# First three norms of a two-layer trunk: where the residual is transposed and where the norm weights are applied

### Which function is being tuned?

```python
def rms_norm(x, gain):
    y = x * lax.rsqrt(jnp.mean(x * x, axis=-1, keepdims=True) + RMS_EPS)
    return y * gain

for layer in range(2):
    h = rms_norm(x, norm_mix[layer])
    proj = h @ w_in[layer]                    # 1024 x 5632: q/k/v of three mixers, merge gates
    ...                                       # attention, w_br, merge with sigmoid gates
    x = x + merged @ w_out[layer]
    h = rms_norm(x, norm_ffn[layer])
    x = x + (swiglu(h, ...) if layer == 0 else moe_swiglu(h, ...))
return rms_norm(x, norm_final)
```

### What was edited?

For n = 0, 1, 2 TensorE transposes `xs` itself. The weight comes as a per-partition column `gain_col` (128 x 3 x 8, laid out on the host) and is applied when the PSUM bank is read: ScalarE by `round_stream` (activation Copy with scale, 128x256 each, four per half), VectorE by `split_stream` (scalar_tensor_tensor, 128x256 each, four per half). `times_gain` goes for these three norms, and with it the load of the broadcast weight that came ahead of `ident` at the start. For n = 3 and the final norm it stays.

The transposes of a seam's first column half move into the last unit of the stage before (n = 1, 3: between the two token tiles of the last output unit; n = 2: ahead of the last quarter of the last down product), those of the second half into the first unit of the next stage (n = 0, 1, 2: between its token tiles). For n = 3 the second half stays after the last unit, behind the 6 filler matmuls. The last `act_transpose` of the dense channel mixer moves into the down product before the last. On ScalarE and VectorE some `static` unit splits change places with the evacuations.

```diff
@@ -311,8 +312,8 @@
                 sp.dma_start(xs[:, :, a], x[0].rearrange("(t p) c -> p t c", p=P)[:, :, a]).then_inc(s_x[ch], 16)
 
             load_x(0)
-            sp.dma_start(gain, row(norm_mix[0], D)).then_inc(s_gain0, 16)
             sp.dma_start(ident[:], c_ident).then_inc(s_ident, 16)
+            sp.dma_start(gain_col[:], gains_T).then_inc(s_gain0, 16)
 
             def fill(u, turn_value, parts):
 
...
@@ -515,14 +514,15 @@
 
             warm = w_hi[:, 0, 0:COL]
 
-            def transpose_stream(n, halves=(0, 1)):
-
-                for half in halves:
-                    if n == 3 and half:
-                        keep_warm(WARM_HALF, bank[4], warm)
-                    pe.wait_ge(s_xg, 4 * n + 2 * half + 2)
-                    transpose_act(norm_call(n), half, h_tok)
-                pe.wait_ge(s_trl, 4 * norm_call(n) + 2)
+            def transpose_stream(n, half):
+
+                if n == 0:
+                    pe.wait_ge(s_x[half], 16)
+                elif n < 3:
+                    pe.wait_ge(s_xs, xs_before(n) - 2 + 2 * half)
+                else:
+                    pe.wait_ge(s_xg, 2 * half + 2)
+                transpose_act(norm_call(n), half, xs if n < 3 else h_tok)
 
             def keep_warm(n, free, filled):
 
...
@@ -611,7 +611,9 @@
                 u = unit0(l)
                 if l == 0:
                     pe.wait_ge(s_ident, 16)
-                transpose_stream(2 * l, (0, 1) if l else (0,))
+                if l == 0:
+                    transpose_stream(0, 0)
+                pe.wait_ge(s_trl, 16 * l + 2)
                 if l == 0:
                     keep_warm(WARM_START, bank[7], t_hi[:, 0:2, :].rearrange("p k t -> p (k t)"))
                 for j in range(2 * IN_CG):
@@ -622,8 +624,8 @@
                         pe.wait_ge(s_evac, 2 * IN_CG * l + 2 * (cg - 2) + 2)
 
                     def between(t, k):
-                        if (l, j, t, k) == (0, 0, 0, 4):
-                            transpose_stream(0, (1,))
+                        if (j, t, k) == (0, 0, 4):
+                            transpose_stream(2 * l, 1)
                         if j >= ATT_SLOT:
                             attention_part(l, 2 * (j - ATT_SLOT) + t, k)
                         if (j, t, k) == (2 * IN_CG - 1, 0, 4):
...
@@ -673,12 +675,19 @@
 
                 square(u + U_OUT + 1, 0, out_bank[1], second_half)
                 pe.wait_ge(s_trl, 16 * l + 8 + 4)
-                for ch in range(2):
-                    square(u + U_OUT + 2 + ch, 1, out_bank[ch])
-
-            def gate_up(u, kh, par, tbs, l_hi, l_lo, ready):
+                square(u + U_OUT + 2, 1, out_bank[0])
+
+                def next_stream(t, k):
+                    if (t, k) == (0, 4):
+                        transpose_stream(2 * l + 1, 0)
+
+                square(u + U_OUT + 3, 1, out_bank[1], next_stream)
+
+            def gate_up(u, kh, par, tbs, l_hi, l_lo, ready, between=None):
                 pe.wait_ge(s_lo, ready)
...
@@ -719,24 +730,43 @@
                     down(u + 2, 1 - par, tbs, acc, done, uval + 3, first, False)
 
             mixer(0)
-            transpose_stream(1)
+            pe.wait_ge(s_trl, 4 * 3 + 2)
 
             def acc2(t, ch):
                 return bank[4 + 2 * ch + t]
 
             n = MIX_UNITS
             for g in range(3):
-                group(n, n, g % 2, TB, acc2, t_hi, t_lo, g, g, g == 1, (s_trl, 4 * 3 + 4) if g == 0 else None)
+                group(n, n, g % 2, TB, acc2, t_hi, t_lo, g, g, g == 1, (s_trl, 4 * 3 + 4) if g == 0 else None,
+                      (lambda: transpose_stream(1, 1)) if g == 0 else None)
                 n += 3 if g else 2
-            with pe.Fori(0, (DENSE_G - 3) // 2) as pair:
+            with pe.Fori(0, (DENSE_G - 5) // 2) as pair:
                 for q in range(2):
                     group(n + 3 * q, pair * RAW + (n + 3 * q), (3 + q) % 2, TB, acc2, t_hi, t_lo, pair * 2 + (3 + q), 1, False)
-            n += 3 * (DENSE_G - 3)
-            act_transpose((DENSE_G - 1) % 2, TB, DENSE_G)
-            down(n, (DENSE_G - 1) % 2, TB, acc2, DENSE_G, n + 1, False, True, halves=True)
+            n += 3 * (DENSE_G - 5)
+            group(n, n, (DENSE_G - 2) % 2, TB, acc2, t_hi, t_lo, DENSE_G - 2, 1, False)
+            n += 3
+            even, odd = (DENSE_G - 1) % 2, (DENSE_G - 2) % 2
+
+            def early_transpose(ch, t):
+                if (ch, t) == (1, 0):
+                    act_transpose(even, TB, DENSE_G)
+
+            def early_stream(ch, t):
+                if (ch, t) == (1, 1):
+                    transpose_stream(2, 0)
+
+            gate_up(n, 0, even, TB, t_hi, t_lo, n + 1)
+            act_transpose(odd, TB, DENSE_G - 1)
+            gate_up(n + 1, 1, even, TB, t_hi, t_lo, n + 2)
+            down(n + 2, odd, TB, acc2, DENSE_G - 1, n + 3, False, False, between=early_transpose)
+            n += 3
+            down(n, even, TB, acc2, DENSE_G, n + 1, False, True, halves=True, between=early_stream)
 
             mixer(1)
-            transpose_stream(3)
+            keep_warm(WARM_HALF, bank[4], warm)
+            transpose_stream(3, 1)
+            pe.wait_ge(s_trl, 4 * 7 + 2)
 
 
             pe.wait_ge(s_rw, 2)
...
@@ -869,6 +899,18 @@
 
                 act.wait_ge(s_var, n + 1)
                 act.activation(std[:], var[:], ACT.Sqrt).then_inc(s_std, 1)
+
+            def round_stream(n, half):
+                if n == 0 and half == 0:
+                    act.wait_ge(s_gain0, 16)
+                call = norm_call(n)
+                for b in (2 * half, 2 * half + 1):
+                    act.wait_ge(s_tr, 4 * call + b + 1)
+                    for k in range(2):
+                        kt = 2 * b + k
+                        last = act.activation(t_hi[:, kt, :], tr_bank(call, b)[:, k * T:(k + 1) * T], ACT.Copy,
+                                              scale=gain_col[:, n, kt:kt + 1])
+                    last.then_inc(s_trh, 1)
 
             def round_transposed(call, half):
...
@@ -961,14 +1003,21 @@
                     if j == U_OUT + 1:
                         round_transposed(4 * l + 2, 1)
                     if j == MIX_UNITS - 1:
+                        if l == 0:
+                            round_stream(1, 0)
+                        else:
+                            round_transposed(4 * l + 3, 0)
                         norm_squares(2 * l + 1, 0)
                         fetch_table(ACT.Sqrt)
                         if l == 0:
+                            norm_squares(1, 1)
+                            round_stream(1, 1)
+                            norm_root(1)
                             static(u + j + SPLIT)
-                        for half in range(2):
-                            round_transposed(4 * l + 3, half)
-                        norm_squares(2 * l + 1, 1)
-                        norm_root(2 * l + 1)
+                        else:
+                            round_transposed(4 * l + 3, 1)
+                            norm_squares(3, 1)
+                            norm_root(3)
                     else:
                         static(u + j + SPLIT)
...
@@ -1023,9 +1072,9 @@
                 n += 3
             round_act((DENSE_G - 1) % 2, TB, DENSE_G)
             static(n + SPLIT - 1)
+            round_stream(2, 0)
+            round_stream(2, 1)
             static(n + SPLIT)
-            for half in range(2):
-                round_transposed(4, half)
             mixer(1)
             act.wait_ge(s_logT, 1)
...
@@ -1161,13 +1210,16 @@
                                       t_hi[:, to, :].bitcast(F32).rearrange("p k t -> p (k t)"),
                                       ALU.subtract).then_inc(s_trl, 1)
 
-            def split_before_transposed(u, call, half):
-
-                if half:
-                    split_transposed(call, 0)
-                static(u)
-                if half:
-                    split_transposed(call, 1)
+            def split_stream(n, half):
+                call = norm_call(n)
+                for b in (2 * half, 2 * half + 1):
+                    dve.wait_ge(s_trh, 4 * call + b + 1)
+                    for k in range(2):
+                        kt = 2 * b + k
+                        last = dve.scalar_tensor_tensor(out=t_lo[:, kt, :], in0=tr_bank(call, b)[:, k * T:(k + 1) * T],
+                                                        scalar=gain_col[:, n, kt:kt + 1], in1=t_hi[:, kt, :].bitcast(F32),
+                                                        op0=ALU.mult, op1=ALU.subtract)
+                    last.then_inc(s_trl, 1)
 
             def apply_rope(l, br):
...
@@ -1271,16 +1323,24 @@
                 split_transposed(4 * l + 2, 1)
                 static(u + U_OUT + SPLIT)
                 static(u + U_OUT + 1 + SPLIT)
-                for ch in range(2):
-                    dve.wait_ge(s_used, u + U_OUT + 2 + ch + 1)
-                    for t in range(TB):
-                        add_to_stream(t, ch, out_bank[ch][t])
```

(90 more changed lines are left out.)

### What did one profiled run look like?

The page is one execution under the profiler, slowest core; times in us unless marked ns, Lnnn a source line. Parts: engine busy times, 40 slices in busy tenths (PEclk is TensorE's granted clock), DMA queues, the critical chain, the costliest instruction groups (busy, mean ns, idle before and its releaser), DMA issues.

```text
span 1666.9 us, 22632 instructions
## 1 busy us (share of the span) xinstructions
PE 1631.0 (98%) x7565; PEld 1333.2 (80%) x7565; DVE 1266.1 (76%) x1240; ACT 1054.3 (63%) x1076; POOL 33.7 (2%) x56
## 2 busy tenths in 40 slices
PE   7999999999999999999999999999999999999997
PEld 6877878887787787888888888888888888888885
DVE  5654664545664476888888888888888888888886
ACT  5455654344555555776776776776776776776775
POOL 0000000000000002400000000000000000000000
PEclk9999999999999998999999999999999999999999
DMA  9533545555453343999999999999999999999993
GB/s 342 188 131 98 164 165 190 189 190 188 153 173 130 101 160 124 333 366 354 350 365 345 350 365 344 350 365 343 349 366 343 350 365 344 350 366 343 341 366 143
DMA packets 331401, 455.99 MB, mean 274 GB/s; under 512 B 15152, under 2 KB 267312, under 8 KB 331360
## 3 DMA queue, kind: packets, MB, share of 16 engines
q1 hardware_dynamic: 330720, 453.14, 80.2%
q0 software_dynamic: 640, 2.30, 0.4%
HBM read 454.34 MB, written 1.05 MB: 273 GB/s over the span
## 4 chain that ended last, share of the span: by engine, by line
PE 96%; DVE 2%; ACT 1%; DMA 0%; issue 0%; DVEq 0%; SPq 0%
PE bank L482 30%; PE bank L484 29%; PE bank L483 29%; PE bank L572 2%; PE bank L693 2%; PE bank L594 1%; PE bank L780 1%; PE bank L779 1%; PE bank L582 1%; PE bank L512 1%; DVE work L1154 0%; DVE xs L1240 0%; PE bank L531 0%; DMA qkT<-in_norm_mix 0%; DVE t_lo L1160 0%
## 5 line engine op out<-in xcount | busy, mean ns | idle before, releaser
L1132 DVE TENSOR_TENSOR w_lo<-raw_ring,w_hi 128x2048 fp32r<-128x2048 f32 x429 | 982.4, 2292 | 266.9 <-ACT w_hi L851 258.3
L851 ACT CAST w_hi<-raw_ring 128x2048 fp32r<-128x2048 f32 x429 | 819.8, 1913 | 160.2 <-PE bank L484 158.7
L482 PE MATMUL bank<-w_hi,xg_hi 128*128 128x512 f32 x896 | 360.4, 402 | 0.0
L484 PE MATMUL bank<-w_hi,xg_lo 128*128 128x512 f32 x896 | 351.4, 392 | 0.0
L483 PE MATMUL bank<-w_lo,xg_hi 128*128 128x512 f32 x896 | 349.8, 390 | 0.0
L482 PE MATMUL bank<-w_hi,t_hi 128*128 128x512 f32 x656 | 265.5, 405 | 1.7 <-DVE gates L1236 1.4
L484 PE MATMUL bank<-w_hi,t_lo 128*128 128x512 f32 x656 | 257.5, 392 | 0.0
L483 PE MATMUL bank<-w_lo,t_hi 128*128 128x512 f32 x656 | 257.3, 392 | 0.0
L482 PE MATMUL bank<-w_hi,aT_hi 128*128 128x512 f32 x536 | 210.1, 392 | 2.3 <-DVE aT_lo L1298 2.3
L484 PE MATMUL bank<-w_hi,aT_lo 128*128 128x512 f32 x536 | 208.9, 390 | 0.0
L483 PE MATMUL bank<-w_lo,aT_hi 128*128 128x512 f32 x536 | 208.6, 389 | 0.0
(11 more groups left out here) (157 smaller groups left out, 1020.1 us busy)
## 6 DMA issues: line engine op xcount, KB each, us to landing
raw_ring<-in_w_moe_gate SPq DMA_DIRECT2D x224, 512.0 KB, 5.3
raw_ring<-in_w_moe_up SPq DMA_DIRECT2D x224, 512.0 KB, 6.5
raw_ring<-in_w_moe_down SPq DMA_DIRECT2D x224, 512.0 KB, 6.0
raw_ring<-in_w_in SPq DMA_DIRECT2D x88, 512.0 KB, 4.6
raw_ring<-in_w_ff_gate SPq DMA_DIRECT2D x22, 512.0 KB, 3.9
raw_ring<-in_w_ff_up SPq DMA_DIRECT2D x22, 512.0 KB, 4.9
raw_ring<-in_w_ff_down SPq DMA_DIRECT2D x22, 512.0 KB, 3.9
raw_ring<-in_w_br SPq DMA_DIRECT2D x16, 512.0 KB, 4.3
```

What stands on the lines that cost most here:

```text
L482: pe.matmul(to, l_hi, r_hi, start=first, stop=False)
L484: return pe.matmul(to, l_lo, r_hi, start=False, stop=last)
L851: act.copy(w_hi[:, u % SPLIT, :], raw_ring[:, u % RAW, :]).then_inc(s_hi, 1)
L1132: dve.tensor_tensor(w_lo[:, s, :], raw_ring[:, u % RAW, :], w_hi[:, s, :].bitcast(F32), ALU.subtract).then_inc(s_lo, 1)
```

### How fast was the old version?

| | before |
|---|---|
| time, median of 3 runs | 1667.2 us |
| the profiled execution: span | 1666.9 us |
| TensorE busy | 1631.0 us, 98% |
| VectorE busy | 1266.1 us, 76% |
| ScalarE busy | 1054.3 us, 63% |
| share of TensorE in the chain that ended last | 96% |
| HBM read | 454.34 MB, 273 GB/s over the span |

### Did it help?

New time over old: 0.9956, so close to no change.

| | before | after |
|---|---|---|
| time, median | 1667.2 us | 1660.2 us |
| the profiled execution: span | 1666.9 us | 1658.6 us |
| TensorE's mean granted clock over it | 0.992 | 0.994 |
| TensorE's half-clock stretches up to the experts, by the granted clock (1.2 instead of 2.4 GHz) | 3.4 us at 231, 422 and 508 us; 10.2 us at 651 us | 13.7 us at 640 us |

The kernel takes 1660.16 us (1659.95 to 1660.58, 4 runs), a ratio of 0.9956 to before with a 95% interval of 0.9944 to 0.9969: 7.0 us less. The profiled executions are 8.3 us apart, since the one of before was among that kernel's longest: a span is about 2 us shorter than the time of the same execution, so the span of 1666.9 us belongs to the run of 1669.2 us and not to the median of 1667.2 us. The experiments come back to this.

A forecast was written before the change was run, and what follows sets the result against it. TensorE was taken to bound the kernel (98% busy), so time off its path at the start and seams reaches the end. Terms -3.5 - 4.8 - 1.3 + 1.0 + 0.2 = -8.4 gave 1658.8 us, range 1655.3 to 1662.8.

The forecast's parts named there:

- small waits: Evacuations, four per half on either engine, should fit behind 2.7 us of one tile's matmuls; cost 0.2 us.
- The start, 1.3 us forecast: Kernel start: broadcast weight load and 1.3 us multiplication go, transposes start near 7 us, longer evacuations return 0.3; gain 1.3 us.
- n = 1, 3.5 us forecast: Seam into the dense stage: the 1.83 us wait for `h_tok` and 1.7 us of clock both vanish; gain 3.5 us.
- n = 2, 4.8 us forecast: Seam into mixer 1: waits of 1.40 us for `aT_lo` and 1.43 us for `h_tok`, plus 1.7 us clock; gain 4.8 us.
- n = 3, a cost of 1.0 us: Ahead of routing: first-half transposes make the last unit end 0.9 us later, so routing starts about 1.0 us later.
- The clock, the term that was mis-sized: TensorE's half clock after the waits at the first two seams: 1.7 us at each, expected to vanish.
- the case where the seams keep their waits: Seams keep 1 to 2 us waits and half clock, routing gains a stretch (about 3 us): near 1671 us; slower: 0.04.

### Why was the prediction nearly right, and where it missed?

The prediction was 1658.8 us, within 1655.3 to 1662.8; the kernel went from 1667.2 to 1660.2 us. **The main cause of the gain is that TensorE no longer stands idle at the seams n = 1 and n = 2.** Take the half-clock time (1.2 instead of 2.4 GHz) off the two profiled spans, half a microsecond for each one of it, as an estimate: 1666.9 - 20.4 / 2 = 1656.7 us before, 1658.6 - 13.7 / 2 = 1651.8 us after. So about 5 us of the 7.0 are idle time, and the other 2 us go with the clock. By place, the idle time gave 1.6 us at the start, about 2.4 us at n = 1 and 2.3 us at n = 2, and n = 3 took 1.1 us back. The idle terms of the prediction (1.3 at the start, 1.8 at n = 1, 3.1 at n = 2, less 1.2 for n = 3 and small waits) add up to 5.0 us too, but that is partly luck: n = 1 gave 0.5 us more and n = 2 0.8 us less than forecast.

- *The start, 1.3 us forecast:* 1.6 us, from errors that nearly cancelled. The load of the broadcast weight did stand in the way, by more than forecast: transposes began 3.7 us earlier, not 1.6. But ScalarE's table load of 1.28 us, which ran at 0.71 us before, now came behind the wait for them, at 6.04 us; the longer evacuation cost 0.5 us where 0.3 was forecast.
- *n = 1, 3.5 us forecast with 1.7 us of clock in it:* 4.05 us between the profiled executions. The prediction took the wait of 1.83 us; the whole gap from the last unit to the first product was 4.06 us, and the 16 transposes in it cost only 1.6 us once they stood inside the units, so about 2.4 us came off.
- *n = 2, 4.8 us forecast with 1.7 us of clock in it:* 4.0 us. A wait of 0.79 us for `t_lo` stayed, where 0.2 us was forecast for all such waits: the last quarter of the down product (6 matmuls, 1.4 us) is shorter than an evacuation of four 128x256 pieces on each of two engines. At n = 1 the whole second token tile (12 matmuls) hides it.
- *What ended the wait at n = 1.* The prediction read the 1.83 us as a wait for the multiplication into `h_tok`. That was one of two chains that ended together: the multiplication ended at 230.04 us, and ScalarE's first evacuated bank was there at about 229.9 us. With the weights folded in and the transposes left in place the kernel took 1667.2 us, no gain: ScalarE rounded a weight unit for 1.9 us ahead of the evacuation, and the gap from unit to unit grew from 4.06 to 4.64 us. With the fold and ScalarE's two steps exchanged, it shrank to 3.2 us and the kernel took 1661.4 us. Moving the transposes into the neighbouring units makes both chains harmless at n = 1, which is why the error did not show in the total. The moves without the fold gave 1664.3 us, so neither part alone brings the 7 us. But the fold with the exchange and no moves at all comes within 1.3 us of the whole change.
- *n = 3, a cost of 1.0 us:* 1.13 us, by the mechanism forecast: the wait grew from 0.44 to 1.35 us, behind a last unit longer by 8 transposes. With n = 3 alone put back the kernel took 1658.2 us, the fastest measured here.
- *The clock, the term that was mis-sized:* 3.4 us forecast, about 2 us measured. Two things were missed. The half clock in routing, put at no change in the sum and named only for the case where the seams keep their waits, lasted 13.7 us instead of 10.2, which gave 1.6 us back. And the half-clock stretches do not all occur in every execution: the fastest of before, with spans 6.5 us below the profiled one, can have kept only some 7 of its 20.4 us, as an estimate. Filler matmuls in the waits of the kernel before, which can take away only the clock's part, brought 2 us in the mean, with an interval that still holds no gain. The prediction read one profile; 42 executions of before lie on three levels, and that profile was on the highest. Between the two profiled executions the clock did give 3.4 us, but 1.45 of them came from the attention part, which no line of the change touches: there the number agrees by luck.

The Trainium skill, "TensorE: Matmul & The Clock Gate", section "What's actually happening", says that what counts TensorE's activity runs free and does not start anew with a kernel, so that a kernel sees different numbers of slow matmuls from run to run. The levels here agree with differing amounts of half clock: one program, mean clocks of 0.992, 0.994 and 0.996. That the free running is their cause, no run here shows.

What stays open is whether the idle time at n = 3 makes the stretch in routing longer. In the kernel after it was 13.7 us in both profiled executions and with n = 3 put back 10.2 us in one; but the kernel with all the moves and the multiplication kept, which has the same n = 3 as after, showed 3.4 us in one of its two shortest executions.

### What carries over to other kernels?

Before taking an operation off a wait, look at what the other engine does in the same gap: here the chains over VectorE's multiplication and over ScalarE's unit copy ended within 0.2 us of each other, and removing the first alone gave nothing, while exchanging two steps of the second gave 5.7 us on top, about 3 us of it idle time. Transposes placed in another unit's time are only free if nothing downstream waits for the end of that unit, as the add at n = 3 did. And count a half-clock stretch that one profile shows as a chance, not as a sum: take the mean clock of several executions first.

### What did the runs show of the hardware?

- Executions of one single-core program lie on levels 2 to 4 us apart that go with the mean granted clock (spans of 1660.4, 1664.6 and 1667 us at 0.996, 0.994 and 0.992). Half-clock stretches were 3.4, 10.2 and 13.7 us long. The same gap did not always bring one: with the weights folded in and the transposes left in place, one execution had gaps of 4.64 us at n = 1 and n = 2 and half clock behind the first only; and behind a wait of 1.58 us in the attention part the clock fell in the profile before, behind one of 1.59 us in the profile after it did not.
- An evacuation in pieces with a column scale costs: four activations of 128x256 took 1.57 us, two casts of 128x512 without a scale 1.06 us, for the same data. The Trainium skill, "ScalarE: Activation LUTs", section "What ACT_TABLE_LOAD costs", gives 186 ns and 0.833 ns per element for an activation, 93 ns more for each per-partition pointer operand, and 93 ns of overlap back to back. Its figures give an estimate of 4 x 0.40 = 1.6 us for the four, and the trace agrees.
- ScalarE's first table load took 1.28 us at 0.71 us in the kernel before, and at 6.04 us, on the path of the start, after. With the moves but not the fold it stayed at 0.71 us, with the fold but not the moves it came at 6.51 us, so the fold moved it. What changed ahead of it is a second wait (for `gain_col`) and the activation with a scale in place of the copy; which of the two moved it was not tried.
